# The first expert of a mixture written out ahead of the loop, with two of its four up pieces held in other memory

## The diff under test

The first expert (`first_work`) is written out ahead of the loop, which starts at 1. Its third up piece goes to `first_mid` and `first_glu`, its fourth to `first_last` (where `u2` was), so places 2 and 3 of `w1` are free for the second expert; SyncE issues the second expert's pieces in the order 2, 0, 3, 1. All eight gated biases are kept, in memory that lies in place 3. The dispatch of the second expert moves behind the first two k of the first expert, that of the third behind its first group, and VectorE turns the first tokens before it finds those of the second expert.

```diff
--- before.py
+++ after.py
@@ -183,7 +183,7 @@
 
 def bias_part(x):
 
-    return x % TT, x // TT, (0, 1, 2, 3, 0, 1, 6, 7)[x]
+    return x % TT, x // TT, x % TT
 
 
 def keep_running(pe, t, count):
@@ -215,6 +215,8 @@
 
         @block.sync
         def _(sp):
+            for q in (2, PAIRS - 1):
+                sp.sem_inc(t.s_w1[q], 16)
             for q in range(4):
                 sp.dma_start(t.xT[:, 2 * q:2 * q + 2, :], t.d_xT[:, 2 * q:2 * q + 2, :]).then_inc(t.s_xT[q], 16)
 
@@ -276,9 +278,15 @@
             sp.dma_start(t.h[:, :, :], t.d_x.rearrange("(a p) d -> p a d", p=P)).then_inc(t.s_x, 16)
 
             sp.wait_ge(t.s_merge, 2 * KB)
-            for q in range(PAIRS - 1):
+            for q in range(2):
                 sp.dma_start(t.w1[:, 2 * q:2 * q + 2, :], t.d_w1[0, q]).then_inc(t.s_w1[q], 16)
             sp.dma_start(t.w2[:, 0:2, :, :], t.d_w2[0, 0]).then_inc(t.s_w2[0], 16)
+
+            sp.wait_ge(t.s_prod, used(N_CHUNK - 1))
+            sp.dma_start(t.first_mid, t.d_w1[0, 2, :, 0, :].rearrange("p (a n) -> p a n", a=2)).then_inc(t.s_wmid, 16)
+            sp.dma_start(t.first_glu[:, 1, :], t.d_w1[0, 2, :, 1, D:]).then_inc(t.s_wmid, 16)
+            sp.wait_ge(t.s_route, 1)
+            sp.dma_start(t.first_glu[:, 0, :], t.d_w1[0, 2, :, 1, 0:D]).then_inc(t.s_wglu, 16)
 
             for j in range(TT):
                 sp.wait_ge(t.s_u2, j + 1)
@@ -1013,15 +1021,30 @@
 
     def moe_sync(sp):
         sp.wait_ge(t.s_gather, 16)
-        sp.dma_start(t.w1[:, KB - 2:KB, :], t.d_w1[0, PAIRS - 1]).then_inc(t.s_w1[PAIRS - 1], 16)
+        sp.dma_start(t.first_last[:, :, :], t.d_w1[0, PAIRS - 1]).then_inc(t.s_wlast, 16)
         sp.dma_start(t.w2[:, 2:4, :, :], t.d_w2[0, 1]).then_inc(t.s_w2[1], 16)
+
+        def second_up(q):
+
+            sp.dma_start(t.w1[:, 2 * q:2 * q + 2, :], t.d_w1[1, q]).then_inc(t.s_w1[q], 16)
+
+        second_up(2)
+        sp.wait_ge(t.s_w1used, 1)
+        second_up(0)
+        sp.wait_ge(t.s_acc, 2 * TT)
+        second_up(3)
+        sp.wait_ge(t.s_w1used, 2)
+        second_up(1)
+        for q in range(2):
+            sp.wait_ge(t.s_w2used, q + 1)
+            sp.dma_start(t.w2[:, 2 * q:2 * q + 2, :, :], t.d_w2[1, q]).then_inc(t.s_w2[q], 16)
         sp.wait_ge(t.s_lists, 1)
         n = piece_count(sp)
         last = sp.value_load(t.lists[0:1, P + 1:P + 2], min_val=E - 1, max_val=E + MORE - 1)
         ready = sp.value_load(t.lists[0:1, P + 2:P + 3], min_val=E - 1, max_val=E + MORE)
 
         sp.dma_start(t.gfin[:, :], t.d_gfin.partition_broadcast(P)).then_inc(t.s_fin, 16)
-        with sp.Fori(1, n) as i:
+        with sp.Fori(2, n) as i:
             e = expert_of(sp, i)
             for q in range(PAIRS):
                 sp.wait_ge(t.s_w1used, i * PAIRS + (q + 1 - PAIRS))
@@ -1124,7 +1147,7 @@
     def moe_tensor(pe):
         def dispatch(i):
 
-            e = i if isinstance(i, int) else expert_of(pe, i)
+            e = i if isinstance(i, int) and i < 2 else expert_of(pe, i)
             pe.wait_ge(t.s_hot, i + 1)
             for j in range(TT):
                 mm = pe.matmul(bank[5][0:CAP, 32:39], t.hot[:, j, :], t.bring[:, j, bass.ds(e, 1), 0:7].rearrange("p a n -> p (a n)"),
@@ -1148,10 +1171,11 @@
                     mm = pe.transpose(bank[PX[c]][:, x * CAP:(x + 1) * CAP], t.xg[0:CAP, k * P:(k + 1) * P], ident[0:CAP, 0:CAP])
                 mm.then_inc(t.s_xt, 1)
 
-        def up(k, g):
-
+        def up(k, g, chunk=None):
+
+            chunk = t.w1[:, k, :].rearrange("p (a n) -> p a n", a=2) if chunk is None else chunk
             for c in range(4):
-                cols = t.w1[:, k, :].rearrange("p (a n) -> p a n", a=2)[:, :, c * FC:(c + 1) * FC]
+                cols = chunk[:, :, c * FC:(c + 1) * FC]
                 mm = pe.matmul(halves(bank[g][c * G:(c + 1) * G, :], FC), t.xe[:, k, PLACE[g]:PLACE[g] + G], cols,
                                start=(k == 0), stop=(k == KB - 1), tile_position=(0, c * G))
             return mm
@@ -1186,6 +1210,48 @@
                     turn_act(i, g + 1)
             if g < NG - 1:
                 mm.then_inc(t.s_y, 1)
+
+        def first_work():
+
+            own = {KB - 2: t.first_last[:, 0, :].rearrange("p (a n) -> p a n", a=2), KB - 1: t.first_last[:, 1, :].rearrange("p (a n) -> p a n", a=2)}
+            own.update({K_EACH: t.first_mid, K_EACH + 1: t.first_glu})
+            last = NG - 1
+            pe.wait_ge(t.s_xe, 2)
+            pe.wait_ge(t.s_hfree, NG)
+            pe.wait_ge(t.s_ae, 1)
+            for k in range(0, K_EACH, 2):
+                pe.wait_ge(t.s_w1[k // 2], 16)
+                for g in range(NG):
+                    for x in range(2):
+                        mm = up(k + x, g)
+                mm.then_inc(t.s_w1used, 1)
+                if k == 0:
+                    pe.wait_ge(t.s_slots, 2)
+                    dispatch(1)
+            pe.wait_ge(t.s_ysb, 1)
+            spread_bias(0)
+            for g in range(NG):
+                if g == last:
+                    pe.wait_ge(t.s_slots, 4)
+                    turn_act(0, 0)
+                for k in range(K_EACH, KB):
+                    if g == 0 and k == K_EACH:
+                        pe.wait_ge(t.s_wmid, 32)
+                        pe.wait_ge(t.s_wglu, 16)
+                    if g == 0 and k == KB - 2:
+                        pe.wait_ge(t.s_wlast, 16)
+                    mm = up(k, g, own.get(k))
+                    if g == last and k % 2:
+                        mm.then_inc(t.s_w1used, 1)
+                if g < last:
+                    mm.then_inc(t.s_up, 1)
+                if g == 0:
+                    pe.wait_ge(t.s_lists, 1)
+                    pe.wait_ge(t.s_slots, 3)
+                    dispatch(2)
+            turn(1)
+            for g in range(NG):
+                down(0, g)
 
         def work(i, tokens):
 
@@ -1240,7 +1306,7 @@
         pe.wait_ge(t.s_gT, 1)
         for x in range(TT):
             gated_bias(pe, t, x)
-        for x in range(TT, len(t.kept)):
+        for x in range(TT, 2 * TT):
             pe.wait_ge(t.s_kept, x - TT + 1)
             gated_bias(pe, t, x)
         keep_running(pe, t, 2)
@@ -1256,16 +1322,13 @@
         pe.wait_ge(t.s_gidx, 1)
         pe.wait_ge(t.s_ranked, 1)
         dispatch(0)
-        pe.wait_ge(t.s_kept, len(t.kept))
+        keep_running(pe, t, 1)
+        pe.wait_ge(t.s_kept, 2 * TT)
         turn(0)
-        pe.wait_ge(t.s_slots, 2)
-        dispatch(1)
-        pe.wait_ge(t.s_efirst, 1)
+        first_work()
         pe.wait_ge(t.s_lists, 1)
-        for x in range(len(t.kept), 2 * TT):
-            gated_bias(pe, t, x)
         n = piece_count(pe)
-        with pe.Fori(0, n) as i:
+        with pe.Fori(1, n) as i:
             tokens = pe.value_load(t.lists[0:1, bass.ds(i + 2 * P, 1)], min_val=0, max_val=SEQ)
             work(i, tokens)
 
@@ -1421,20 +1484,17 @@
         dve.tensor_copy(t.first[:, :], bank[6][:, 0:P]).then_inc(t.s_efirst, 1)
         pick(0)
         slots(0, pre, 0)
+        turn(0)
         find(1, pre, 0)
-        turn(0)
         slots(1, pre, 0)
         dve.wait_ge(t.s_efirst, 1)
         dve.wait_ge(t.s_lists, 1)
         n = piece_count(dve)
-        for x in (6, 7, 0, 1, 2, 3, 4, 5):
+        for x in range(2 * TT):
             j, c, b = bias_part(x)
             half = t.h[:, j, c * SEQ:(c + 1) * SEQ]
-            if x < len(t.kept):
-                dve.wait_ge(t.s_kept, x + 1)
-            else:
-                dve.wait_ge(t.s_bias, x + 1)
-            dve.tensor_tensor(half, half, t.kept[x] if x < len(t.kept) else bank[b][:, :], ALU.add).then_inc(t.s_acc, 1)
+            dve.wait_ge(t.s_kept, x + 1)
+            dve.tensor_tensor(half, half, t.kept[x], ALU.add).then_inc(t.s_acc, 1)
         STEPS = 3 + 4 + 2 * NG
         with dve.Fori(0, n) as i:
             step, base = Chain(dve, t.s_step), i * STEPS
@@ -1559,6 +1619,7 @@
         t.sig = halves(ring[:, 3328:4096], FC)
 
         mix, mix_r = rounded("mix", [P, 4096])
+        mix_end = nc.sbuf_base
         t.mix = t.hT = halves(mix[:, :], SEQ)
         t.u_hi = t.mix_lo = halves(mix_r[:, :], SEQ)
         t.a = halves(mix[:, 0:768], FC)
@@ -1592,8 +1653,11 @@
         t.rot, t.rotated = (x_first, x_second), (y_first, x_second)
         t.ang, t.pos_i = x_first, y_first[:, :].bitcast(I32)
         t.rstd, t.odd = (sb(x, [P, 512]) for x in ("rstd", "odd"))
-        t.kept = tuple(rope[:, x * SEQ:(x + 1) * SEQ] for x in range(2)) + tuple(angles[:, x * SEQ:(x + 1) * SEQ] for x in range(2)) + (
-            t.rstd[:, :], spare[:, :])
+        t.kept = tuple(big[:, 12288 + x * SEQ:12288 + (x + 1) * SEQ] for x in range(2 * TT))
+        t.first_last = halves(xT[:, :], 2 * D)
+        t.first_mid = halves(nc.alloc_sbuf_tensor_at("first_mid", (P, 3 * D), F32, offset=start + 8192)[:, :], 3 * D // 2)[:, :, 0:D]
+        far = (start + 4096 - (mix_end - 4096)) // 4
```

(4 more changed lines are left out.)

## The computation

```python
u2 = rms_norm(h, g_ffn_norm)
gate, top_idx = softmax(top_k(u2 @ w_router + b_router, 4))
for e in range(32):                       # tokens of expert e
    glu, lin = split(x_e @ w_mlp1[e] + b_mlp1[e])      # 1024 x 2048, 8 MB
    a = min(glu, 7) * sigmoid(1.702 * glu) * (clip(lin, -7, 7) + 1)
    y_e = a @ w_mlp2[e] + b_mlp2[e]                    # 1024 x 1024, 4 MB
h = h + sum(gate * y_e)
out = rms_norm(h, g_final)
```

## Baseline

| | |
|---|---|
| median of three runs | 1511.57 us |
| profiled execution | 1512.59 us, span 1510.8 us |
| TensorE, VectorE, ScalarE busy | 1397.8, 704.5, 594.9 us of the span |
| HBM read | 471.55 MB |
| chain that ended last | TensorE 54%, DMA 26%, VectorE 8%, issue 5% |
| first gather landed, last two pieces of the first expert issued | 486.85 us |
| last two bias products; first up matmul of the first expert | 490.40; 492.48 us |
| its first 48 matmuls end; dispatch of the third expert | 499.1; 499.06 us |
| turn of the first group's result (L1167) | 512.29 us |
| first up matmul of the second expert | 528.93 us |

### Its profile

The page is one execution under the profiler, slowest core; times in us unless marked ns, Lnnn a source line. Parts: engine busy times, 40 slices in busy tenths (PEclk is TensorE's granted clock), DMA queues, the critical chain, the costliest instruction groups (busy, mean ns, idle before and its releaser), DMA issues.

```text
span 1510.8 us, 34607 instructions
## 1 busy us (share of the span) xinstructions
PE 1397.8 (93%) x13065; PEld 737.7 (49%) x13066; DVE 704.5 (47%) x1751; ACT 594.9 (39%) x1193; POOL 313.9 (21%) x208
## 2 busy tenths in 40 slices
PE   6999899899998999999999999999999999999882
PEld 4888677566876343433334334343343433434331
DVE  7999996786216423322333223332233323333237
ACT  4544347654315243333334333342333423333323
POOL 2778763412642000000000000000000000000000
PEclk9999999999998999999999999999999999999996
DMA  4222334012246899999999999999999999999996
GB/s 174 98 97 83 115 114 102 33 40 69 102 162 279 339 422 428 427 428 428 429 427 425 419 427 424 424 418 414 427 409 429 420 411 427 416 425 413 428 398 259
DMA packets 52942, 476.30 MB, mean 315 GB/s; under 512 B 10000, under 2 KB 10384, under 8 KB 28272
## 3 DMA queue, kind: packets, MB, share of 16 engines
q1 hardware_dynamic: 43280, 457.55, 73.9%
q0 software_dynamic: 8480, 16.79, 2.9%
q10 hardware_dynamic: 1152, 1.57, 0.3%
HBM read 471.55 MB, written 17.96 MB: 324 GB/s over the span
## 4 chain that ended last, share of the span: by engine, by line
PE 54%; DMA 26%; DVE 8%; issue 5%; ACT 3%; POOL 2%; DVEq 1%; SPq 0%; POOLq 0%; ACTq 0%
DMA big<-in_d_w 22%; PE bank L1155 22%; PE bank L564 12%; PE bank L1181 12%; DMA y_rows<-mix,sidx 4%; PE bank L1167 2%; POOL ring_r L299 1%; DVE bank L825 1%; PE bank L1148 1%; PE bank L668 1%; POOL odd L322 1%; ACT mix L1113 1%; PE bank L681 1%; DVE sm L877 1%; DVE negm L880 1%
## 5 line engine op out<-in xcount | busy, mean ns | idle before, releaser
L1155 PE MATMUL bank<-big,ring 128*32 128x512 f32 x4992 | 567.7, 600 | 34.4 <-issue 17.2
L1155 PEld LDWEIGHTS bank<-big,ring 128*32 128x32 f32 x4992 | 152.0, 110 | 366.5 <-issue 329.1
L1181 PE MATMUL bank<-big,mix 128*32 128x256 f32 x4992 | 291.8, 381 | 9.8 <-DMA big<-in_d_w 9.8
L1181 PEld LDWEIGHTS bank<-big,mix 128*32 128x32 f32 x4992 | 151.2, 110 | 118.6 <-DMA big<-in_d_w 15.6
L1113 ACT ACTIVATE mix<-bank,sgate 32x256 f32<-32x256 f32 x384 | 178.4, 465 | 73.8 <-PE bank L1181 69.7
L1101 ACT ACTIVATE ring<-ring 128x256 f32<-128x256 f32 x96 | 40.0, 416 | 304.1 <-DVE ring L1328 304.1
L1051 POOL DMA_INDIRECT ring<-u_rows,gidx x34 | 36.8, 1083 | 554.4 <-PE bank L1148 543.4
L1098 ACT ACT_TABLE_LOAD x32 | 41.1, 1283 | 237.2 <-PE bank L1139 237.2
L564 PE MATMUL bank<-mix_r,sm_r 128*128 128x512 f32 x304 | 120.3, 396 | 7.2 <-POOL ring_r L299 7.0
L564 PE MATMUL bank<-mix_r,ring_r 128*128 128x512 f32 x320 | 125.3, 392 | 0.0
L564 PE MATMUL bank<-uT_r,sm_r 128*128 128x512 f32 x304 | 118.9, 391 | 0.0
(11 more groups left out here) (304 smaller groups left out, 1699.0 us busy)
## 6 DMA issues: line engine op xcount, KB each, us to landing
big<-in_d_w SPq DMA_DIRECT2D x192, 2048.0 KB, 20.6
ring<-in_d_dense SPq DMA_DIRECT2D x66, 512.0 KB, 3.2
big<-y_rows SPq DMA_DIRECT2D x2, 2048.0 KB, 21.0
xT<-in_d_xT SPq DMA_DIRECT2D x4, 512.0 KB, 5.7
uT<-in_d_x SPq DMA_DIRECT2D x1, 2048.0 KB, 8.4
u_rows<-xT SPq DMA_DIRECT2D x4, 512.0 KB, 3.0
xT<-y_rows SPq DMA_DIRECT2D x1, 2048.0 KB, 14.3
xT<-y_rows SPq DMA_DIRECT2D x4, 512.0 KB, 5.4
```

What stands on the lines that cost most here:

```text
L1155: mm = pe.matmul(halves(bank[g][c * G:(c + 1) * G, :], FC), t.xe[:, k, PLACE[g]:PLACE[g] + G], cols, start=(k == 0), stop=(k == KB - 1), t ...
L1181: mm = pe.matmul(bank[PY[g % 2]][c * G:(c + 1) * G, 0:FC], t.aT[:, g, x, b * G:(b + 1) * G], t.w2[:, b, x, c * FC:(c + 1) * FC], start=(b ...
```

## Timing with the edit

The kernel needs nearly the same time, 0.22% more.

The change takes 1515.41 us, median of 20 runs (1513.11 to 1517.89), against 1511.53 us of the kernel before (20 runs). The ratio is 1.0022, 95% interval 1.0015 to 1.0029: 3.3 us slower (2.3 to 4.4); the two medians lie 3.9 us apart. The forecast was 1513.3 us (1509.8 to 1517.0), "within 0.3%", and the time fell inside it. Not every step held, as the traces show.

What follows compares the result with a forecast made beforehand. TensorE was taken to bound the kernel until the first expert frees the down places, then saturated DMA to the end. A start 0.2 us later plus a 1.5 us stall, all passed on, gave 1513.3 us (1509.8 to 1517.0).

Steps and rivals of the forecast that it cites:

- within 0.3%: Whole kernel: the changed time stays within 0.3% of the kernel before, chance 0.82 (faster 0.07, slower 0.11).
- what bounds the kernel: Around the change: TensorE bounds until it frees the two down places at 527.09 us, then DMA saturated at 428 GB/s.
- the end follows the first expert's end: Saturated stretch to the kernel's end: what counts is when the first expert ends; 0.2 + 1.5 us all passed on.
- the early bytes are worth nothing: Second expert's up pieces, issued at about 487 instead of 499.34 us: no gain, since TensorE does not wait for them before.
- the stall: First expert: TensorE waits 0.7 to 2.5 us for VectorE's first gating, delayed by the second gather; 1.5 in the sum.
- from the rows to the first gated result: VectorE after the second gather's rows arrive: 0.9 us of slot work for the third expert and 2.25 of gating.
- The two things that were to make it clearly slower: Gather over 13 us in the full queue and first-time code waits: together 6 us, 1518 us; slower had chance 0.11.
- the first expert's start: First expert's matmuls on TensorE: start 0.2 us later, two more bias products and a filler against about 2 us removed.

## Looking back

### Why the prediction was right, and where it was not

**The main cause: a load that the restructuring carried along, and a stall that used up what the change had won.** Against the kernel before, TensorE's first expert began 3.1 us earlier and its first 48 passes ran 1.3 us faster, and then lost the 4.4 us again: 2.87 in a wait for VectorE's first gated result, 1.2 at a slower clock behind it, 0.5 in small parts. So the first down piece of the second expert came 0.2 us later than before, and what is left of the slowdown in the traces is the load. The 512 KB of the final norm's gains stood behind the first expert's loads, at 490 us, ahead of a stretch in which the DMA had free time (239 GB/s in 510 to 520). With the second expert's issues taken out of the loop it came behind them, at 531 us, into the stretch that is saturated to the end. Put back alone, the changed kernel took 1512.14 us instead of 1515.41, ratio to the kernel before 1.0002 (0.9993 to 1.0011). With only the second expert's pieces held back, which takes away half of that wait and the slower clock, it took 1511.25. With both it took 1509.74, ratio 0.9988 (0.9978 to 0.9998). Made late alone in the kernel before, the load cost 1.7 us (1513.18 against 1511.52).

**The load's size.** In the traces it costs 1.5 to 1.7 us in four kernels with the load late (the changed one, the same with the second dispatch put back, the same with the pieces held, and the kernel before with only the load made late), against the 1.2 of its bytes at 428 GB/s; no run shows where the 0.3 to 0.5 us above its bytes come from. The medians with the load late and early give 3.3 us for the changed kernel, 2.1 with the second dispatch back ahead, 1.5 with the pieces held, and 1.7 for the kernel before. As each ratio is known to about 1.5 us only, these four do not differ for certain from each other or from the traces.

**Right: what bounds the kernel, and that the end follows the first expert's end.** The prediction said that the saturated stretch opens when TensorE frees the first down place, at 527 us, and passes any shift on. It did: with the gains' load early, the shift of the first down piece (-0.9, -1.4 and -2.5 us) was that of the ninth expert's within 0.04 us, and the pieces held with the load early took 1509.74 us. In the changed kernel the DMA moved 414 to 429 GB/s in every stretch looked at from 530 to 1450 us. The Trainium skill (HBM Reference) puts a core that streams alone at about 425 GB/s, bounded by its DMA engines, and the trace agrees.

**Missed: a term of the sum.** The forecast listed as moved only the second expert's up pieces, and its sum held nothing for a load moved later. The diff did not show it as a changed line: `gfin` was context, and the lines added above it moved it. A term of 1.2 us by its bytes was to be had from the profile before.

**Wrong: that the early bytes are worth nothing.** They are worth less. With the second expert's pieces held back as before the change, and all else changed, the kernel took 1511.25 us, 4.2 less. The second expert never waited for them. But the indirect gather of its token rows, issued into the queue that they kept full, took 10.1 us from issue to landing, where it took 4.9 with the pieces held (5.9 with the load early as well, 8.6 in the kernel before). VectorE waited 1.68 us for it, and with that TensorE waited 2.87 us for the first gated result, where it waited 1.32 with the pieces held; then the granted clock fell (0.83 in 510 to 520), and 32 passes took 4.8 us instead of 3.6. With the pieces held the clock stayed at 1.00 there. From the first gather's landing to the first down piece it was 39.84 us with the pieces early and 36.84 with them held: 3.0 us. What makes up the rest of the 4.2 between the medians stays open. The Trainium skill (DMA: Bandwidth & Descriptors, Queues, rings and completion order) says that a DMA engine takes turns between the queue rows that have work; that the gather was slower beside a busy row, 10.1 against 4.9 us, agrees with it.

**Right mechanism, too small: the stall.** The dispatch of the second expert was moved behind the first matmuls and the gather with it; a wait of 0.7 to 2.5 us was forecast, with 1.5 in the sum. It was 2.87 us, and 1.2 more for the slower clock behind it, which the sum did not hold. One term was mis-sized: from the rows to the first gated result the forecast gave VectorE 3.15 us (0.9 of slot work and 2.25 of gating), and it took 4.4. That VectorE work is also why the wait does not vanish. With the second expert's dispatch put back ahead of the first matmul, so that VectorE no longer waited for the gather, it was still 1.33 us: the third expert's dispatch had moved behind the first group, and the slot work that follows it now stood right ahead of the first gating. No run puts that third dispatch back. With the second dispatch put back the kernel took 1513.61 us, 1.8 less. The two things that were to make it clearly slower, a gather of over 13 us and waits in code run for the first time, did not come: the gather took 10.95 us from list to rows, and the 2.87 us were TensorE's only wait of note within its first expert.

**Wrong size and sign: the first expert's start.** The forecast was 0.2 us later; it was 3.1 us earlier (489.34 for 492.48), and the first 48 passes took 5.36 us for 6.65. The last bias products were ahead of the routing list instead of behind the turn, and TensorE ran at a higher clock there (0.83 in 480 to 490, 0.58 before), so that two more products cost nothing. The same held in every run that keeps the changed order: counted from the first gather's landing, the first expert began 1.9 to 2.1 us later in four runs, and 5.6 in the two of the old order. This error of 4.6 us (3.3 for the start, 1.3 for the passes) in favour of the change and the terms against it that were missing or too small (wait and clock 2.6, load 1.5 to 1.7) largely cancelled. That the time lay in the range is partly luck of that kind.

**Open.** At the ninth expert the profiled run of the changed kernel is 1.9 us behind that of the kernel before: 0.2 at the first down piece, and 1.7 with the load. The ratio says 3.3 (2.3 to 4.4). The two profiled executions themselves lie only 1.4 us apart (1514.01 and 1512.59), the one 1.4 below its median, the other 1.1 above, so they do not hold the whole difference. The first expert's time differs from run to run by the clock, and one profile does not tell its mean.

### What to carry to other kernels

When a loop's first turns are written out ahead of it, everything that stood between the old code and the loop moves too. List each transfer of the queue with its old and new time, and ask of each whether it now lies in the stretch where the DMA is full; there even a small one costs time, here 1.5 to 1.7 us for 512 KB. Free room ahead of a stretch bound by DMA is worth something only if the consumer waits for those bytes, and filling it can slow a small transfer that an engine waits for, as it slowed the gather here: before issuing bulk early, look for such a transfer in flight.

### What the runs showed of the hardware

An indirect gather with a list of up to 96 rows took very different times from issue to landing, by what lay in the bulk queue. The second gather took 4.9 and 5.9 us in the two runs whose queue ran out soon behind its issue, 8.3 and 8.6 in the two of the old order, and 9.4 to 11.7 in the four whose queue stayed full. In the three runs whose queue then stood nearly still for a microsecond (8 to 74 GB/s), it landed 1 to 2 us after that began. For the third gather, issued near 518 us, it was the other way round: 3.4 us in the changed kernel, whose queue was about to run dry, and 11.0 in the kernel before, which had pieces under way.

The first 48 passes of the first expert took 5.36, 6.65 or 8.32 us in different runs. The last two are of the same TensorE code, started at 492.48 and 492.49 us, with the granted clock of 490 to 500 at 0.83 and at 0.66, a mix of its levels of 1.2 and 2.4 GHz. The Trainium skill (TensorE: Matmul & The Clock Gate, Part 1) says that the number of slow matmuls at the start of one and the same kernel varies from run to run. These two runs show such a spread in the middle of a kernel. Here that moves the whole saturated stretch: the first down piece came 1.53 us later in the run with 8.32.
